# Long convolutions on eight cores: where the second half of the complex product is written

## The diff under test

The first product takes the signal's real part for both halves (`uu[:, 0:1, :]`, repeated) times `g`, and goes to `p` as before. The second takes the imaginary part times `g` with its halves swapped, and goes to PSUM bank 4 instead of `tmp[2]`. Each of the two joining operations then reads one half of `p` in SBUF and one half of bank 4 in PSUM, where it read two operands in SBUF. The number and the sizes of the operations are the same.

```diff
--- before.py
+++ after.py
@@ -2079,18 +2079,20 @@
                         dve.wait_ge(s["ytl"], 4 * it + j - 1)
                     g = Gs[:, j, :].rearrange("p (r c) -> p r c", r=2)
                     uu = bank(b).rearrange("p (r c) -> p r c", r=2)
-                    tt(p[:, :], bank(b), Gs[:, j, :], ALU.mult)
-                    ins = tt(tmp[2][:, :].rearrange("p (r c) -> p r c", r=2), uu, g[:, ::-1, :], ALU.mult)
+
+                    pp, qq = (x.rearrange("p (r c) -> p r c", r=2) for x in (p[:, :], bank(4)))
+                    tt(pp, uu[:, 0:1, :].to_broadcast([P, 2, HC]), g, ALU.mult)
+                    ins = tt(qq, uu[:, 1:2, :].to_broadcast([P, 2, HC]), g[:, ::-1, :], ALU.mult)
                     if j:
                         ins.then_inc(bank_free[b], 1)
                         wait(dve, taken[("Us", it, j)])
-                        tt(p[:, 0:HC], p[:, 0:HC], p[:, HC:T], ALU.subtract)
-                        tt(p[:, HC:T], tmp[2][:, 0:HC], tmp[2][:, HC:T], ALU.add).then_inc(s["yt"], 1)
+                        tt(p[:, 0:HC], p[:, 0:HC], bank(4, HC), ALU.subtract)
+                        tt(p[:, HC:T], p[:, HC:T], bank(4, HC, HC), ALU.add).then_inc(s["yt"], 1)
                     else:
 
                         later = cst[:, C_AT["LATER"]:C_AT["LATER"] + 1]
-                        after().scalar_tensor_tensor(p[:, 0:HC], p[:, HC:T], later, p[:, 0:HC], ALU.mult, ALU.add)
-                        tt(p[:, HC:T], tmp[2][:, 0:HC], tmp[2][:, HC:T], ALU.add)
+                        after().scalar_tensor_tensor(p[:, 0:HC], bank(4, HC), later, p[:, 0:HC], ALU.mult, ALU.add)
+                        tt(p[:, HC:T], p[:, HC:T], bank(4, HC, HC), ALU.add)
                         link(tt(p[0:1, HC:T], bank(b, HC, HC)[0:1], Gs[0:1, j, HC:T], ALU.mult))
                         dve.drain().then_inc(bank_free[b], 1)
                         dve.drain().then_inc(s["yt"], 1)
```

## What the kernel has to compute

```python
def long_conv(u, h_fwd, h_bwd, bias):
    n = u.shape[1]
    n_fft = 2 * n
    spec_f = jnp.fft.rfft(h_fwd, n=n_fft, axis=0)
    spec_b = jnp.fft.rfft(h_bwd, n=n_fft, axis=0)
    y_f = jnp.fft.irfft(jnp.fft.rfft(u, n=n_fft, axis=1) * spec_f, n=n_fft, axis=1)[:, :n]
    y_b = jnp.fft.irfft(jnp.fft.rfft(u[:, ::-1], n=n_fft, axis=1) * spec_b, n=n_fft, axis=1)[:, :n][:, ::-1]
    return y_f + y_b + u * bias

    y = v
    for o, g in enumerate((g1, g2)):
        y = g * long_conv(y, filt[:, o, 0], filt[:, o, 1], bias[o])
```

## Baseline

| | us |
|---|---|
| median of 3 runs | 647.02 |
| lowest and highest of them | 643.32, 647.4 |
| the profiled execution, whole | 640.73 |
| its slowest core (5), span | 638.9 |
| busy in that span: TensorE, VectorE, ScalarE, GpSimd | 493.3, 323.6, 189.4, 172.9 |

### Profiler output for the unedited kernel

One profiled execution on the slowest core, in us unless ns is written; L12 is line 12 of the kernel. 1 busy time (PEld: TensorE's weight loads), 2 busy tenths in 40 slices (PEclk: granted clock), 3 DMA queues, 4 the chain that ended last, 5 costly groups with the idle time before them and its releaser, 6 DMA issues.

```text
span 638.9 us, 7761 instructions; the slowest of 8 cores (634.5 to 638.9 us)
## 1 busy us (share of the span) xinstructions
PE 493.3 (77%) x2693; PEld 312.7 (49%) x2693; DVE 323.6 (51%) x609; ACT 189.4 (30%) x277; POOL 172.9 (27%) x233
## 2 busy tenths in 40 slices
PE   1762999768997847967786696979698677599894
PEld 1611887666575414456533555565584642233331
DVE  1688741545375444349899436847768651200101
ACT  3436222423342434265670212121311311100300
POOL 0009980000001880064688121312313030000000
PEclk9985999988998867999999659879899788688777
DMA  8999139201930410222799434631827999999970
GB/s 236 336 321 317 61 69 137 66 4 36 253 93 7 138 66 1 66 84 62 231 270 318 143 94 170 215 114 36 294 67 254 309 326 330 339 333 331 332 256 16
DMA packets 39298, 113.96 MB, mean 178 GB/s; under 512 B 2329, under 2 KB 13209, under 8 KB 35676
## 3 DMA queue, kind: packets, MB, share of 16 engines
q1 hardware_dynamic: 35168, 102.64, 50.6%
q10 hardware_dynamic: 4092, 10.83, 6.9%
HBM read 111.63 MB, written 0.26 MB: 175 GB/s over the span
## 4 chain that ended last, share of the span: by engine, by line
PE 49%; DVE 30%; issue 6%; DMA 5%; ACT 5%; SPq 2%; DVEq 1%; POOL 1%; ACTq 1%; POOLq 0%
PE PS L563 16%; DVE tmp L1582 7%; PE PS L556 6%; PE PS L557 5%; PE PS L558 5%; DMA first_plain<-in_ada_w 5%; DVE sz L1582 3%; DVE tw L1582 3%; PE PS L976 2%; DVE sd L1582 2%; PE PS L699 1%; PE PS L783 1%; DVE sw L1582 1%; SPq L2339 1%; PE PS L815 1%
## 5 line engine op out<-in xcount | busy, mean ns | idle before, releaser
L563 PE MATMUL PS<-late_plain,mT 128*64 128x512 f32 (+1 forms) x184 | 46.1, 669 | 1.7 <-ACTq L1531 1.7
L2157 POOL TENSOR_TENSOR y_lo<-tw,y_hi 128x1024 fp32r<-128x1024 f32 x8 | 19.0, 2373 | 88.1 <-ACT y_hi L1155 88.1
L556 PE MATMUL PS<-h_hi,whi 128*128 128x512 f32 x80 | 33.0, 413 | 6.6 <-DVE wlo L1585 6.6
L1585 DVE TENSOR_TENSOR wlo<-raw,whi 128x1024 fp32r<-128x1024 f32 (+1 forms) x14 | 18.6, 1331 | 31.7 <-ACT whi L1148 30.9
L558 PE MATMUL PS<-h_hi,wlo 128*128 128x512 f32 x80 | 32.0, 400 | 0.0
L557 PE MATMUL PS<-h_lo,whi 128*128 128x512 f32 x80 | 32.0, 400 | 0.0
L2157 POOL TENSOR_TENSOR y_lo<-tmp,y_hi 128x512 fp32r<-128x512 f32 x16 | 20.4, 1277 | 41.3 <-ACT y_hi L1155 41.3
L2228 POOL MEMSET cbd<- 128x2048 f32 x1 | 1.8, 1804 | 108.6 <-ACTq L1151 108.6
L563 PE MATMUL PS<-plain,silx 128*64 128x512 f32 x128 | 30.3, 628 | 1.0 <-issue 1.0
L563 PEld LDWEIGHTS PS<-late_plain,mT 128*64 128x64 f32 x184 | 14.8, 158 | 31.5 <-issue 29.2
L1582 DVE TENSOR_TENSOR gF<-PS,gF 128x512 f32<-128x512 f32 (+1 forms) x3 | 1.9, 646 | 50.2 <-PE PS L563 49.7
(11 more groups left out here) (385 smaller groups left out, 1286.7 us busy)
## 6 DMA issues: line engine op xcount, KB each, us to landing
plain<-in_ada_w SPq DMA_DIRECT2D x21, 1024.0 KB, 11.6
plain<-in_w_in SPq DMA_DIRECT2D x15, 1024.0 KB, 14.2
late_plain<-in_ffn_w_gu SPq DMA_DIRECT2D x13, 1024.0 KB, 19.8
raw<-in_w_in SPq DMA_DIRECT2D x12, 512.0 KB, 6.2
late_plain<-in_ffn_w_down SPq DMA_DIRECT2D x6, 1024.0 KB, 23.3
plain<-in_ffn_w_down SPq DMA_DIRECT2D x5, 1024.0 KB, 23.1
late_plain<-in_ffn_w_gu SPq DMA_DIRECT2D x6, 768.0 KB, 19.8
plain<-in_window SPq DMA_DIRECT2D x4, 1024.0 KB, 7.2
```

The lines of the kernel that those rows point to most:

```text
L556: pe.matmul(o, w[0], x[0], start=first, stop=False)
L563: ins = pe.matmul(PS[half(hf), 512 * b:512 * b + n], x, w[hf], start=first, stop=last)
L1585: return after().tensor_tensor(o, x, hi_.bitcast(F32), ALU.subtract)
L2157: return pool.tensor_tensor(o, x, y, op)
```

## A guess before measuring

VectorE was taken to set the convolutions' pace, stalled beside GpSimd. Of 8.5 us of stalls removed, 4.7 reach stream-bound cores; the slowest core falls 5.0, so 647.0 - 5.0 = 642.0 us, range 637.5 to 645.5.

## On the chip

New time over old: 0.9886, so faster.

On the chip that also timed the kernel before, the changed kernel takes 636.62 us (median of 4 runs, 634.87 to 639.15) against 645.39 (4 runs, 643.32 to 647.40): a ratio of 0.9886, with an interval of 0.9847 to 0.9924. The profiled executions are 640.7 and 636.05 us. On a second chip, with more runs, the ratio is 0.9877 (0.9839 to 0.9914). Applied to the 647.0 us from which the prediction started, 0.9886 gives 639.6 us where 642.0 was forecast.

What follows compares the result with a forecast made beforehand.

Steps and rivals of the forecast that it cites:

- The stalls go: VectorE in the four convolutions: 3.9 us of stalls in the sums and 4.6 in L2092 vanish, together 8.5 us.
- the rival in which the stalls stay: VectorE's operations joining SBUF and PSUM still stand behind GpSimd; nothing or little gained, 645 to 647 us; chance 0.17.
- The price of PSUM: VectorE's 16 products and 32 joining operations: PSUM access costs 0.1 us at most, taken as 0.
- The 1.6 us: Skill-page estimate: 65 ns extra on each of 24 operations in the first two convolutions, making the time 643.6 us.
- The rival that bank 4 would cost 0.18 us or more an operation: VectorE's 48 operations pay for bank 4 beside TensorE's writes; slower than before, about 653 us at 0.3 each; chance 0.06.
- Does it pass to TensorE: In the convolutions each saving (2.0, 2.7, 2.7, 1.0 us) is covered by a TensorE wait and so reaches TensorE.
- TensorE's clock: First convolution's matmuls after the wait: clock effect taken as 0, bounds 2.5 us gained to 0.9 us lost.
- What the tail does with it: Weight stream from 482 us: only 4.7 us won ahead of it count; 3.7 us become longer w_down waits.
- The sign that the forecast named: Core 0's w_down waits some 3.7 us longer; no longer wait and an end 8.5 us earlier would refute the tail step.
- The sum: Slowest core becomes core 3 at 633.9 us, 5.0 below 638.9; 647.0 - 5.0 = 642.0 us.
- the 3.7 us that were said to stay in the stream: Savings in the third and fourth convolutions, expected to turn into longer waits for w_down in the last matmuls.
- The case that all of it arrives: Rival: TensorE sets the tail on every core, none waits for w_down, all 8.5 us count: 638.5 us; chance 0.25.

Runs made afterwards that it cites:

- split_sbuf: The kernel before with the products regrouped as in the change, but the second product still written to SBUF: 640.13 us, ratio 1.0008.
- the double passes: GpSimd's low-part operation done twice in the first steps: kernel before 658.11 us (one execution), changed kernel 648.34 and 667.66 us.
- again: The changed kernel unaltered, with more runs on a second chip: 632.45 us, ratio 0.9877 to the kernel before.
- after: The changed kernel itself, on the first chip: 636.62 us, ratio 0.9886 to the kernel before; its profiled execution took 636.05 us.
- early_only: The changed kernel with the second product in PSUM in the first two convolutions only, in SBUF in the others: 634.34 us, ratio 0.9909.
- after_early: The changed kernel with the last weight stream started earlier by a looser wait on the filter's slot: 632.78 us, ratio 0.9867 to before.

## Afterwards

### Why the prediction was right or wrong

**The stalls go: right, and to the size.** 8.5 us were forecast, and the groups have them: 28 sums at 421 ns, L2094 at 483. That part of the rival in which the stalls stay falls with that; `split_sbuf` and the double passes show the mechanism.

**The price of PSUM: right as a zero, one size off.** Reading costs nothing (421 ns against 425). Writing costs 9 ns on each of 16 products of 128 x 512, 0.14 us in all, and the 28 sums give back 4 ns each, 0.11 us; the sum of both, 0.03 us, is inside the bound of 0.1. The size that was off is that of the write, 9 ns where 3 were read from a smaller operation. The 1.6 us that the estimate from the Trainium skill (Perfetto Trace Analysis, Optimizing Scalar/DVE Operations) would take back are not in the groups. The rival that bank 4 would cost 0.18 us or more an operation falls too.

**Does it pass to TensorE: right.** TensorE's waits on `y_lo` fell from 19.0 to 10.8 us, 8.2 of 8.5, from core 5 to core 4; core 5 itself has 10.6 after.

**TensorE's clock: the term of 0 was too small.** The first convolution's return to time (its matmuls on `iv_hi`) takes 7.5 us of TensorE in the mean of the eight cores before, and 6.6 after (6.8 in `again`). Three cores after and three in `again` are down to 5.9, with the clock full. Core 3 before and after:

```profile
419.50:426.00 6.50, 3.59 (x17) 3.60 (x18) 5.19 (x11) 2.01 (x3) 1.27 (x1) 0.59 0.93 299
```

```profile
419.50:426.00 6.50, 4.88 (x41) 4.68 (x40) 4.65 (x10) 2.61 (x4) 1.27 (x1) 1.00 0.98 327
```

TensorE waits 4.3 us ahead of them before and 1.6 after. Cores 0, 4 and 5 still fall to a low clock, behind waits of 2.0 to 2.3 us; cores 6 and 7 have another reason, told in the last section. So the gain is one of some cores: 0.9 us in the mean, 2.5 at most was the forecast's bound.

**What the tail does with it: the mechanism right for some cores, the size too small.** From VectorE's first product to the stream's start it was 76.0 us in the mean before and is 70.7 after: 5.2 us, which is the forecast's 4.7 and part of what the clock gives. What is won behind that start largely stays in the stream: nothing measurable for the last two convolutions alone, nothing left at all with the stream held back, and 0.5% for a stream earlier and in another order, without any of the change. From the stream's start `again` reaches w_out 6.0 us sooner than the kernel with PSUM in the first two alone (56.7 against 62.7 us), and the end 1.1 us later (142.1 against 141.0). Against `split_sbuf`, on the same chip, the stream's start comes 5.7 us earlier behind VectorE's first product (70.6 against 76.4), and from there to the end it is 142.1 against 141.8: there nothing that was won behind the start arrives.

The sign that the forecast named was core 0: waits longer by some 3.7 us, or else no longer wait and an end 8.5 us earlier. It shows something of both. Its waits are 2.5 us longer, and it ends 8.6 us earlier (637.3 to 628.7): 6.0 us by the stream's earlier start, of which 1.5 are an earlier first product of VectorE, and 2.4 between the stream's start and the end. That last part was to stay in the stream.

Also, the forecast took the change in the slowest core for 5.0 us, from core 3, which was to get 4.7. That core went from 638.6 to 628.8; core 5, which was to get 8.5, got 6.7. Which core is tied to the stream is not a property of the core: in the execution after, cores 2 to 5 wait 2.2 us or less for weights at a granted clock of about 0.8, and in `again` cores 0, 1 and 4 to 7 wait 8 to 13 us at 0.95 to 1.00. The reading of one core from one execution was too fine.

**The sum.** Forecast were 5.0 us; the medians differ by 645.4 - 636.6 = 8.8 us on the first chip and 639.6 - 632.5 = 7.1 on the second, and the ratios make 7.4 and 7.9 of it. The profiled executions differ by 4.7, and the mean of the cores' spans by 5.5, which is what the steps add up to: 4.7, and most of a microsecond of clock. So the direction and the mechanism held, and the term that was mis-sized is the 5.0: the clock's 0.9 us was left out, and the 2 us or so that the timed runs have on top of that, which their intervals (2.4 us to either side) can hold, are open. They may be a part of the 3.7 us that were said to stay in the stream, as on core 0, but the profiled executions of the second chip don't show them. On the second chip the whole change is 1.9 us faster than its first half (632.45 and 634.34), but the intervals of the two overlap, so this last piece isn't settled. The forecast gave 0.34 to faster by over 1%; at 0.9886, with an interval from 0.8% to 1.5%, it came out just past that bound. The case that all of it arrives was named at 638.5 us, and 639.6 lies nearer to it than to 642.0. Its reason, a tail that hardly waits for loads, holds for a part of the cores: four of the eight before, six after and two in `again` wait 3.0 us or less. It doesn't hold for the kernel's time as a whole, since holding the stream back took all of the gain. That 642.0 and 639.6 lie in the same range doesn't prove the account of the tail; the experiments carry it, as far as they go.

### What to carry to other kernels

In this kernel a VectorE operation with two fp32 operands in SBUF that meets a `tensor_tensor` of GpSimd stands until that one is over. If one operand comes from a product just made, leaving the product in a free PSUM bank took the stall away, for 9 ns a product of 128 x 512. Before you count such a gain, look for the load stream that ends last and for the event that starts it: here what was won ahead of that event counted, and what was won behind it mostly turned into waits. And if the stream is started earlier, look at what the next loads in the queue wait for: a gap there can take a part of it back.

### What was not expected of the hardware

Two passes of GpSimd with 0.21 us between them do not keep VectorE out for both: the standing operation comes to its end behind the first pass, and the next one then stands through the second, 2.24 and 2.48 us one after the other.

TensorE's clock falls, or doesn't, behind waits that are much alike. In `after` and `again`, the six cores that waited 1.0 to 1.6 us for `y_lo` ahead of the first convolution's return to time spent 5.9 us on it, and the eight that waited 1.9 to 2.3 us spent 7.3. The wait alone doesn't decide it: with 1.7 us, core 5 of `early_only` spent 5.9 and core 0 of `after_early` 7.3. Core 3 of `again` is one of the eight; its matmuls take 0.28 us at first and 0.4 a few matmuls later, where core 3 after has a median of 0.283:

```profile
417.75 0.39 PE L556 MATMUL PS<-y_hi,iv_hi 128*128 128x256 f32 x1 [2.02 <-POOL y_lo L2159]
417.97 0.28 PE L557 MATMUL PS<-y_lo,iv_hi 128*128 128x256 f32 x1
...
418.71 0.41 PE L556 MATMUL PS<-y_hi,iv_hi 128*128 128x256 f32 x1
```

The last two cores, 6 and 7 of `after`, waited only 0.7 us and spent 6.55. Their clock didn't fall behind the wait: it was granted at 0.81 ahead of it and behind it, and the matmuls on `fw_hi` ahead of it take 0.304 us too, where core 3 has 0.283. Core 6:

```profile
414.00:420.00 6.00, 6.00 (x44) 5.69 (x43) 5.22 (x10) 3.08 (x5) 2.58 (x2) 0.81 0.98 277
422.50:427.50 5.00, 5.00 (x40) 5.00 (x39) 2.06 (x4) 0.60 (x1) 0.00 (x0) 0.81 0.95 336
```
